# Attention blocks handled in units of two heads, with scores alternating between two pairs of PSUM banks

### What is the reference?

```python
DILATION_GROUPS = ((128, 1), (512, 4), (2048, 16)); BLOCK = 128
proj = x @ w_in            # q | k | v (3 groups x 8 heads x 64) | ssm input | gates
q, k = apply_rope(q, pos), apply_rope(k, pos)
for g, (window, dilation) in enumerate(DILATION_GROUPS):
    # blocks of 128 queries of one phase, against their own and the previous block of keys
    scores = einsum("bnqrhd,bnkrhd->bnrhqk", qb, kw) / sqrt(64)
    scores = where((dist >= 0) & (dist <= back) & (key_sub >= 0), scores, NEG_INF)
    probs  = softmax(scores);  out_g = einsum("bnrhqk,bnkrhd->bnqrhd", probs, vw)
attn = sum over g of out_g, weighted by the softmax denominators
# then: S5 state-space branch, gated merge, w_out, LayerNorm, SwiGLU, LayerNorm
```

### What does the change do?

Each block becomes two units of two heads. A unit's scores go to banks 0 and 1 or to banks 2 and 3, in turn, so the scores of unit u+2 wait for the exponential of unit u. TensorE issues scores two units ahead. The exponential takes two heads; each mask takes two heads, so there are twice as many of either, each over half as many elements. The value matmuls are split by unit; the PSUM bank and the accumulation into ACC stay one per block. Counts of matmuls and their shapes stay as they were.

```diff
-                e.wait_ge(p_pv, it * 16 + bi + 1)
+                e.wait_ge(p_pv, 2 * (it * 16 + bi + 1))
...
-            def scores(bi):
-                if bi == 0:
+            def scores(u):
+                bi, hp = divmod(u, 2)
+                if u == 0:
...
-                else:
-                    e.wait_ge(a_exp, 16 * it + bi)
-                for hh in range(4):
+                elif u >= 2:
+                    e.wait_ge(a_exp, 32 * it + u - 1)
+                for hh in (2 * hp, 2 * hp + 1):
                     for ki, kb in enumerate(key_blocks(it, bi)):
                         for half in range(2):
-                            ins = e.matmul(PSALL[:, hh, ki * 128:(ki + 1) * 128],
+                            ins = e.matmul(PSALL[:, 2 * (u % 2) + hh % 2, ki * 128:(ki + 1) * 128],
...
-            def values(bi):
+            def values(u):
+                bi, hp = divmod(u, 2)
                 kbs = key_blocks(it, bi)
-                e.wait_ge(g_sel, n_masks[it, bi])
+                e.wait_ge(g_sel, n_masks[it, bi, hp])
...
-                if 16 * it + bi >= 2:
+                if hp == 0 and 16 * it + bi >= 2:
                     e.wait_ge(v_acc, 16 * it + bi - 1)
-                for hh in range(4):
+                for hh in (2 * hp, 2 * hp + 1):
...
             scores(0)
-            for bi in range(16):
-                if bi + 1 < 16:
-                    scores(bi + 1)
-                values(bi)
+            scores(1)
+            for u in range(32):
+                if u + 2 < 32:
+                    scores(u + 2)
+                values(u)
...
-                e.wait_ge(p_qk, n + 1)
-                if n >= 2:
-                    e.wait_ge(p_pv, n - 1)
-                e.activation(out=PB[bi % 2][:, :, 0:nk, :],
-                             in_=PSALL[:, 0:4, 0:nk * 128].rearrange("p h (k q) -> p h k q", k=nk),
-                             func=AF.Exp, scale=0.125).then_inc(a_exp, 1)
+                for hp in range(2):
+                    n = 32 * it + 2 * bi + hp
+                    e.wait_ge(p_qk, n + 1)
+                    if n >= 4:
+                        e.wait_ge(p_pv, n - 3)
+                    e.activation(out=PB[bi % 2][:, 2 * hp:2 * hp + 2, 0:nk, :],
+                                 in_=PSALL[:, 2 * hp:2 * hp + 2, 0:nk * 128].rearrange("p h (k q) -> p h k q", k=nk),
+                                 func=AF.Exp, scale=0.125).then_inc(a_exp, 1)
...
-                e.wait_ge(a_exp, 16 * it + bi + 1)
                 kbs = key_blocks(it, bi)
-                for ki, kb in enumerate(kbs):
-                    pv = PB[bi % 2][:, :, ki, :]
-                    sg = 1 if kb == bi else -1
-                    e.affine_select(out=pv, in_=pv, pattern=[[0, 4], [sg, 128]], base=0, channel_multiplier=-sg,
-                                    compare_op=ALU.is_ge, fill=0.0).then_inc(g_sel, 1)
+                for hp in range(2):
+                    e.wait_ge(a_exp, 32 * it + 2 * bi + hp + 1)
+                    for ki, kb in enumerate(kbs):
+                        pv = PB[bi % 2][:, 2 * hp:2 * hp + 2, ki, :]
+                        sg = 1 if kb == bi else -1
+                        e.affine_select(out=pv, in_=pv, pattern=[[0, 2], [sg, 128]], base=0, channel_multiplier=-sg,
+                                        compare_op=ALU.is_ge, fill=0.0).then_inc(g_sel, 1)
```

More of the change, by code:

```diff
@@ L252, in build_program @@
         for blk in range(16):
-            count += len(key_blocks(it, blk))
-            n_masks[it, blk] = count
+            for hp in range(2):
+                count += len(key_blocks(it, blk))
+                n_masks[it, blk, hp] = count
     def block_cols(t, d, bi):
@@ L681, in pe_program @@
                     elif it:
-                        e.wait_ge(a_exp, 16 * it)
+                        e.wait_ge(a_exp, 32 * it)
                     else:
@@ L709, in scores @@
                 ins.then_inc(p_qk, 1)
-            def values(bi):
+            def values(u):
+                bi, hp = divmod(u, 2)
                 kbs = key_blocks(it, bi)
-                e.wait_ge(g_sel, n_masks[it, bi])
-                if it == 0 and bi == 0:
+                e.wait_ge(g_sel, n_masks[it, bi, hp])
+                if it == 0 and u == 0:
                     e.wait_ge(g_vones, 1)
                     e.wait_ge(v_gen, V["tap", 3])
-                if 16 * it + bi >= 2:
+                if hp == 0 and 16 * it + bi >= 2:
                     e.wait_ge(v_acc, 16 * it + bi - 1)
-                for hh in range(4):
+                for hh in (2 * hp, 2 * hp + 1):
                     for ki, kb in enumerate(kbs):
@@ L827, in chunk_states @@
             else:
-                e.wait_ge(a_exp, 96)
+                e.wait_ge(a_exp, 192)
             for g8 in range(8):
@@ L1007, in act_program @@
             for bi in range(16):
-                n = 16 * it + bi
                 nk = len(key_blocks(it, bi))
-                e.wait_ge(p_qk, n + 1)
-                if n >= 2:
-                    e.wait_ge(p_pv, n - 1)
-                e.activation(out=PB[bi % 2][:, :, 0:nk, :],
-                             in_=PSALL[:, 0:4, 0:nk * 128].rearrange("p h (k q) -> p h k q", k=nk),
-                             func=AF.Exp, scale=0.125).then_inc(a_exp, 1)
+                for hp in range(2):
[6 more added lines that the diff above has]
+                                 func=AF.Exp, scale=0.125).then_inc(a_exp, 1)
                 if 1 <= it <= 4 and bi == 13:
@@ L1355, in sp_program @@
             elif q == 1:
-                e.wait_ge(p_qk, 96)
+                e.wait_ge(p_qk, 192)
                 e.wait_ge(p_v, 48)
```

### What does the profiler show before the change?

How to read it: one execution, slowest core, us unless ns; L and a number is a source line. 1 busy time by engine, 2 the same in 40 slices (tenths; PEclk the granted TensorE clock), 3 DMA queues, 4 the chain that set the end, 5 groups by cost and what they waited for, 6 DMA issues and landing times.

```text
span 1541.4 us, 20457 instructions; the slowest of 8 cores (1529.2 to 1541.4 us)
## 1 busy us (share of the span) xinstructions
PE 1224.1 (79%) x7440; PEld 641.6 (42%) x7528; DVE 676.8 (44%) x922; ACT 418.2 (27%) x518; POOL 396.3 (26%) x369
## 2 busy tenths in 40 slices
PE   3781468778765967844499999959999999999995
PEld 2650144635344454522244444424444444444442
DVE  4860436465744646463722445434524124224223
ACT  3550031322245032352222152504312112112111
POOL 4720244343314443210011242603303003003003
PEclk9985668768785867755699999979999999999998
DMA  9439407356630806339822343374635415415201
GB/s 166 101 91 131 105 1 95 57 96 83 96 55 11 134 2 103 96 96 203 231 99 82 110 167 120 124 245 147 234 124 183 159 68 185 157 69 184 76 14 68
DMA packets 40577, 176.13 MB, mean 114 GB/s; under 512 B 5056, under 2 KB 13888, under 8 KB 30272
## 3 DMA queue, kind: packets, MB, share of 16 engines
q0 software_dynamic: 11920, 66.62, 23.9%
q1 hardware_dynamic: 28560, 108.20, 21.1%
HBM read 188.48 MB, written 49.27 MB: 154 GB/s over the span
## 4 chain that ended last, share of the span: by engine, by line
PE 68%; DVE 8%; ACT 6%; SPq 5%; issue 4%; DMA 4%; POOL 4%; ACTq 0%; DVEq 0%; POOLq 0%
PE ps L975 20%; PE ps L688 11%; PE ps L994 10%; PE ps L906 7%; PE ps L743 5%; SPq L1334 3%; ACT PB L1013 3%; PE ps L944 3%; POOL PB L1250 3%; PE ps L705 3%; PE ps L721 2%; SPq L1365 2%; PE ps L914 2%; PE ps L919 2%; DMA XJ<-x 2%
## 5 line engine op out<-in xcount | busy, mean ns | idle before, releaser
L975 PE MATMUL ps<-xT,WF 128*128 128x512 bf16 x1379 | 305.8, 382 | 2.0 <-issue 0.4
L688 PE MATMUL ps<-xT,WB 128*128 128x512 bf16 x750 | 180.2, 404 | 55.0 <-DVE rt L293 53.0
L975 PEld LDWEIGHTS ps<-xT,WF 128*128 128x128 bf16 x1408 | 138.1, 98 | 168.8 <-issue 5.2
L994 PE MATMUL ps<-Wdn,AT 128*128 128x512 bf16 x689 | 153.0, 382 | 5.6 <-DVE AT L641 3.4
L641 DVE TENSOR_TENSOR AT<-ps,SG 128x512 bf16<-128x512 f32 x88 | 60.9, 692 | 212.7 <-PE ps L975 201.4
L1250 POOL TENSOR_SCALAR_AFFINE_SELECT PB<-PB 128x512 bf16<-128x512 bf16 x150 | 103.3, 707 | 187.0 <-ACT PB L1013 186.6
L688 PEld LDWEIGHTS ps<-xT,WB 128*128 128x128 bf16 x768 | 78.9, 103 | 155.1 <-issue 85.4
L1302 POOL TENSOR_TENSOR PRE<-PRE,LN 128x1024 f32<-128x1024 f32 x16 | 37.4, 2341 | 362.0 <-DVE PRE L626 362.0
L721 PE MATMUL ps<-PB,Vaug 128*128 128x128 bf16 x600 | 78.6, 303 | 52.1 <-POOL PB L1250 39.0
L321 DVE TENSOR_TENSOR ACC<-ps,ACC 128x512 f32<-128x512 f32 x64 | 68.7, 1077 | 114.0 <-PE ps L721 113.6
L906 PE MATMUL ps<-xT,WG 128*128 128x512 bf16 x505 | 114.9, 380 | 0.4
(11 more groups left out here) (161 smaller groups left out, 1459.4 us busy)
## 6 DMA issues: line engine op xcount, KB each, us to landing
WF<-ffb SPq DMA_DIRECT2D x44, 1024.0 KB, 6.6
WG<-gtb SPq DMA_DIRECT2D x32, 512.0 KB, 3.4
ffb<-w_ff POOLq DMA_DIRECT2D x11, 1024.0 KB, 34.8
WB<-w_qkv POOLq DMA_DIRECT2D x6, 1536.0 KB, 15.1
XJ<-x POOLq DMA_DIRECT2D x16, 512.0 KB, 3.8
hscr<-HT POOLq DMA_DIRECT2D x16, 512.0 KB, 4.0
XJ<-hscr SPq DMA_DIRECT2D x16, 512.0 KB, 4.1
out<-PRE POOLq DMA_DIRECT2D x16, 512.0 KB, 3.2
```

The source lines that it names most:

```text
L688: ins = e.matmul(PS[bank], lhsT=wb[:, kt, off:off + 128], rhs=xT[:, kt, tc * 512:(tc + 1) * 512], start=(kt == 0), stop=(kt == NKT - 1))
L975: ins = e.matmul(PS[2 * (f % 2) + which], lhsT=WF[kk % NWS][:, kt, which, (f % 2) * 128:(f % 2) * 128 + 128], rhs=xT[:, kt, qt * 512:(qt + ...
L994: ins = e.matmul(PS[4 + nh], lhsT=AT[:, f, jj * 128:(jj + 1) * 128], rhs=Wdn[:, f, nh * 512:(nh + 1) * 512], start=(f == 0), stop=(f == 21))
```

### How long did it take before?

| | |
|---|---|
| three timed runs, median (lowest to highest) | 1598.69 us (1545.13 to 1701.48) |
| profiled execution, its own time | 1542.92 us |
| its span, slowest core (all cores) | 1541.4 us (1529.2 to 1541.4) |
| TensorE matmul busy | 1224.1 us, 79% |
| VectorE / ScalarE / GpSimd busy | 676.8 / 418.2 / 396.3 us |
| first to last exponential (line 1013) | 206.1 to 660.9 us, 96 of them |
| score matmuls (line 705): busy, idle before | 61.6 us, 57.0 us |
| value matmuls (line 721): busy, idle before | 78.6 us, 52.1 us |

### What was predicted before the run?

No engine was taken as full: a ring of waits bounds the attention blocks, some 187 us of the span. Opening it, net of added work, was to save about 17 us, giving 1525 us, range 1490 to 1560.

### What happened to the run time?

The kernel needs nearly the same time, 0.29% more.

The changed kernel takes 1547.97 us (median of 20 runs), the kernel before, on the same chip, 1543.86 us (20 runs). The ratio is 1.0029, 95% interval 1.0019 to 1.0039: 4.5 us slower (0.0029 x 1543.86). The forecast was 1525. Some executions of either kernel took 3 to 12% longer than the rest, two of the first three of the kernel before among them; the ratio compares the others.

A forecast was written before the change was run, and what follows sets the result against it.

The forecast's parts named there:

- the gain forecast for the blocks: Attention blocks: 54 two-key blocks gain 0.2 us each and 42 one-key blocks 0.15, about 17 us less.
- the ring: Attention blocks: exponential, next block's scores, next exponential wait in turn, 2.21 us per two-key block; the change opens it.
- The lost overlap of the row strips: TensorE scores: two heads a unit lose half the overlap; a two-key block's scores go from 0.65 to 0.9 to 1.3 us.
- the one-key block, put at 1.45 us: One-key attention blocks, 42 of them: from 1.61 us to about 1.45, a gain of 0.15 each.
- the 2.0 forecast: Two-key attention blocks, 54 of them: from 2.21 us on average to about 2.0, TensorE work 1.9 to 2.3.
- fixed part: GpSimd masks in two-key blocks: twice as many, fixed cost per mask small, so GpSimd stays near 1.4 us.
- the hope that a denser stream would win some of it back: TensorE clock in the attention stage, granted 0.50: a denser stream may regain some, the way to the range's low end.
- The prediction's case for a slower kernel: Lost strip overlap at half clock: two-key block 2.5 us, one-key 1.9, about 28 us more; slower by over 2%: chance 0.13.

### Why was the prediction wrong?

The kernel was forecast at 1525 us, about 17 us faster, and came out 0.29% slower, 1547.97 against 1543.86 us. That it still lies between 1490 and 1560, the range given, is owed to the width of the range; the gain forecast for the blocks did not come.

**Main cause.** After the change TensorE itself sets the pace of an attention block that no late mask disturbs, and its own work per block had grown to the old period of a two-key block and beyond that of a one-key block. A two-key block needed 0.96 us for values and some 0.55 to 0.65 for scores; it now needs 4 x 0.545 = 2.18 us, where the ring of waits had made it 2.21. A one-key block of dilation 16 went from 1.60 to 1.86 us. Leaving out half of the score matmuls cut the changed kernel by 27 us, and its one-key blocks from 1.86 to 1.38 us. Cutting the masks to an eighth of their columns left undisturbed blocks at 2.17 and 1.86 us. In the rounds with state-space work late masks came on top (below).

**That the ring (exponential, scores of the next block, next exponential) would open: right.** TensorE's idle time ahead of the values fell from 52.1 to 15.0 us, and undisturbed blocks show no gap. It bought next to nothing there, because the work that filled the gaps was new.

**The lost overlap of the row strips: named, but priced only for two-key blocks.** A score matmul uses 32 of the array's 128 rows; the scores of four heads use four such strips, those of two heads two. The prediction gave a two-key block's scores 0.9 to 1.3 us with two heads a unit, and they take 1.09. With four heads' scores in a row and a third pair of banks, 16 scores took 0.58 us on four strips and 0.98 on two, and the kernel 1510.91 and 1520.45 us. The step that failed is the one-key block, put at 1.45 us, 0.15 under the old period, with no price for TensorE: each of its two units keeps TensorE busy with scores for 0.66 us, nearly as long as the whole block did before (0.69), and the block takes 1.86. In the two dilation-16 rounds 32 blocks at +0.26 instead of -0.15 are 13 us of the miss; the other ten one-key blocks were not measured apart.

**The switches between scores and values: left out.** A block had two and has four. A group of four values takes 0.545 us where half of a group of eight takes 0.48. With a third pair of banks and two strips at a time in both, two switches in place of four made a block 0.23 us shorter, so I estimate a switch at about 0.12 us. The Trainium skill, "TensorEngine Tiling (Array Packing)", Key Properties, says that a change of tiling mode drains TensorE; scores use 32-row strips and values the whole array. The runs agree that the change costs time; that it is a drain, no run here shows. So a two-key block came to 2.18 us and not the 2.0 forecast, and its gain was 0.03 us, not 0.2.

**The masks: fixed part about as estimated (a block's four take 2 x 0.76 = 1.52 us, put near 1.4); the late ones were not counted.** The prediction put all 96 blocks at their undisturbed periods, 187 us in all, while the rounds of the kernel before took 202.8. A mask that began with a state-space operation on VectorE took 1.48 us in place of 0.40, and two units ahead TensorE still waited 0.70 us. The second dilation-1 round, which has state-space work, lost 3.1 us; with the masks cut to an eighth it took 38.3 us and not 41.6. A third pair of score banks alone, TensorE three units ahead and undisturbed blocks unchanged, took some 21 us off the changed kernel, most of it in the rounds with state-space work, and left it 1.1% faster than the kernel before (1528.97 us). So TensorE's added work kept the undisturbed blocks from gaining, and a look-ahead one unit short kept the disturbed rounds from it.

**The clock: the hope that a denser stream would win some of it back failed.** In the windows of the changed kernel (length; busy time of TensorE, weight loads, VectorE, ScalarE, GpSimd; granted clock) an attention stretch and a projection stretch read:

```profile
206.00:231.00 25.00, 25.00 (x279) 15.97 (x278) 8.22 (x12) 13.73 (x24) 17.75 (x48) 0.50 0.01 2
...
607.00:624.00 17.00, 17.00 (x102) 10.33 (x101) 12.95 (x22) 1.20 (x2) 7.94 (x5) 1.00 0.45 66
```

TensorE is busy without a gap in both and was granted 0.50, the lower level (1.2 GHz), in the first and 1.00 in the second. The Trainium skill, "TensorE: Matmul & The Clock Gate", Part 1, says that activity releases the throttle; here 25 us of scores and values without a gap did not.

**The sum.** Blocks were to give 17 us. The six rounds of blocks, each from its first exponential to the end of its last, took 8.9 us more in all (202.8 to 211.7); the stretches from there to the next stage took 5.0 less (12.2 to 7.2), where the last masks and values are those of half a block: +3.9 of +4.5 us. The rest is not put down to a cause. Against the forecast of 17 us the rounds miss 26: the two of dilation 16 12.9 (8.1 us longer, forecast 4.8 shorter), the second of dilation 1 6.3, the other three 6.8 together. The 5.0 us at the tails, which the prediction did not count, hid part of this. The prediction's case for a slower kernel (1570 us) had the mechanism and the one-key block (1.9 us) right and the two-key block too dear (2.5).

What each part is worth, in the order in which it was put in, as ratios to the kernel before: changed kernel 1.0029; third pair of banks 0.9891; scores and values two units at a time, on two strips, 0.985; the same on four strips 0.978. The split depends on that order, and by time alone the step from 0.9891 to 0.985 is not clear, as their intervals touch (0.9862 to 0.9919, 0.9835 to 0.9866). On four strips a two-key block takes 1.83 us and no longer ends by TensorE's work alone; what bounds it there was not tested.

### What carries over to other kernels?

Before cutting a block into smaller units to look further ahead, price the unit on the engine that issues it: what ran side by side inside the block (row strips) must still run side by side inside the unit, and each change between kinds of matmul is paid once per unit. Look-ahead can be bought with another buffer while the engine's groups stay large: scores of two units in a row with a third pair of banks gave 2.2% where the split alone lost 0.3%. And when a wait goes away, add up the busy time per block of the engine that waited: if it equals the old period, nothing is won.

### What did the runs show of the hardware?

- Two strips against four: 16 score matmuls of 128 columns took 0.98 us on two strips and 0.58 on four, at the granted clock of 0.50.
- In the dilation-16 rounds, where queries and keys are read at a stride of 16 elements, one score matmul less on each strip saved 0.24 us (0.60 to 0.36) at that clock; the eight scores of a unit at dilation 1, four on each strip, took 0.545 in all. Why was not tested.
- A mask of 128x256 took 0.41 us alone, also beside an addition from PSUM on VectorE (mask 645.10 to 645.51, addition 644.85 to 645.91 us), and 0.76 for two in a row. One that began with a state-space operation of 1.22 us on VectorE, which reads two SBUF tensors, took 1.48.
- Going from scores to values or back cost about 0.12 us at that clock, an estimate from blocks of 2.17 and 1.94 us with four and two such changes.
- Twenty-five microseconds of gapless score and value matmuls stayed at a granted clock of 0.50.
